# The q/k/v chunks copied out of PSUM by ScalarE before the short convolution

### What is the reference?

```python
proj = jnp.einsum("bld,de->ble", x, w_in)
...
qkv_c, qkv_state = causal_dwconv(qkv, qkv_prev, qkv_conv_w)   # width 4, per channel
qkv_c = jax.nn.silu(qkv_c)
q, k, v = jnp.split(qkv_c, 3, axis=-1)
...
o, s_final = gated_delta_rule(q, k, v, g, beta, s0)
...
mixed = jnp.concatenate([out_conv, out_dn, out_mem], axis=-1)
h = jnp.einsum("ble,ed->bld", mixed, w_out)
y = layer_norm(DEEPNORM_ALPHA * x + h, ln_g, ln_b)
```

### What does the change do?

ScalarE copies each chunk with its history (up to 345 columns) from PSUM to one buffer `raw` in SBUF, and this copy gives the bank back. The start of the accumulator (tap 3) and taps 0 to 2 read `raw`. The copy waits for the last tap of the chunk before. The samples' convolution goes to an accumulator of its own, `accS`, six slots after the chunk, with its SiLU a slot later and with semaphores of its own.

```diff
-        accs = sb(dl2, [128, 940])
-        acc = [accs[:, 470 * i:470 * i + 470] for i in range(2)]
+        raw = sb(dl2, [128, 345])
+        accs = sb(dl2, [128, 684])
+        acc = [accs[:, 342 * i:342 * i + 342] for i in range(2)]
+        accS = sb(dl2, [128, 16, 8])
...
                 # TensorE, first matmul of a chunk
                                 if ci >= 2:
-                                    f = FROM[ci - 2]
                                     e.wait_ge(s_tap, ci - 1)
-                                    if f in CONVN:
-                                        e.wait_ge(s_cv, CONVN[f])
...
                 # ScalarE, one slot after the chunk's last matmul
-                            if CONVN[c] > 2:
-                                e.wait_ge(s_sil, sil(CONV_AT[CONVN[c] - 2]))
                             if c in OWNS:
                                 m = OWNS[c]
                                 if m > 1:
-                                    e.wait_ge(s_cv, CONVN[OWN_AT[m - 1]])
+                                    e.wait_ge(s_cvS, m - 1)
...
-                            e.activation(out=acc[CONVN[c] % 2][:, 0:w], in_=bk[:, 3:3 + w], func=AF.Copy, scale=...).then_inc(s_tap, 1)
+                            if CONVN[c] > 1:
+                                e.wait_ge(s_cv, CONVN[c] - 1)
+                            e.copy(out=raw[:, 0:3 + w], in_=bk[:, 0:3 + w]).then_inc(s_tap, 1)
+                            if CONVN[c] > 2:
+                                e.wait_ge(s_sil, sil(CONV_AT[CONVN[c] - 2]))
+                            e.wait_ge(s_tap, CI[c] + 1)
+                            e.activation(out=acc[CONVN[c] % 2][:, 0:w], in_=raw[:, 3:3 + w], func=AF.Copy, scale=...).then_inc(s_ac, 1)
...
+                        for c in P_END.get(prev(b, j, 7), []):
                             if c in OWNS:
-                                e.activation(out=(kTs, vTs, qTs)[x][:, h, :], in_=acc[CONVN[c] % 2][:, 342:470], func=AF.Silu).then_inc(s_sil, 1)
+                                e.wait_ge(s_cvS, OWNS[c])
+                                e.activation(out=(kTs, vTs, qTs)[c[1]][:, c[0] % 8, :], in_=accS[:].rearrange("p s l -> p (s l)"), func=AF.Silu).then_inc(s_silS, 1)
...
                 # VectorE
-                            e.wait_ge(s_tap, CI[c] + 1)
-                            if c in OWNS and qs[0] == 0:
-                                sv = av[:, 342:470].rearrange("p (s l) -> p s l", l=8)
-                                ...   (tap 3 and taps 0 to 2 of the samples)
+                            e.wait_ge(s_ac, CONVN[c])
                             for q in qs:
                                 o.wait()
-                                ins = e.scalar_tensor_tensor(out=av[:, 0:w], in0=bk[:, q:q + w], ...)
+                                ins = e.scalar_tensor_tensor(out=av[:, 0:w], in0=raw[:, q:q + w], ...)
...
+                        for c in P_END.get(prev(b, j, 6), []):
+                            if c not in OWNS:
+                                continue
+                            ...
+                            e.wait_ge(s_pre, m)
+                            if m > 1:
+                                e.wait_ge(s_silS, m - 1)
+                            o.inc(e.tensor_scalar(out=accS[:], in0=pres[:, :, 3:11], scalar1=cw[3], scalar2=None, op0=ALU.mult))
+                            for q in range(3):
+                                o.wait()
+                                ins = e.scalar_tensor_tensor(out=accS[:], in0=pres[:, :, q:q + 8], scalar=cw[q], in1=accS[:], op0=ALU.mult, op1=ALU.add)
+                                ...
```

More of the change, by code:

```diff
@@ L273, in build_nc @@
         vT = [sb(dl2, [128, 1024], BF) for _ in range(2)]
-        accs = sb(dl2, [128, 940])
-        acc = [accs[:, 470 * i:470 * i + 470] for i in range(2)]
+        raw = sb(dl2, [128, 345])
+        accs = sb(dl2, [128, 684])
+        acc = [accs[:, 342 * i:342 * i + 342] for i in range(2)]
+        s_ac = sem("s_pac")
         kvst = [accs[:, 256 * i:256 * i + 256] for i in range(2)]
@@ L280, in build_nc @@
         pres = sb(dl2, [128, 16, 11])
+        accS = sb(dl2, [128, 16, 8])
+        s_cvS, s_silS = sem("s_pcvS"), sem("s_psilS")
         hist = [sb(dl2, [128, 3, 48]) for _ in range(2)]
@@ L411, in build_nc @@
                         OWN_AT[OWNS[c]] = c
-        FROM = {ci: c for c, ci in CI.items()}
         def sil(c):
-            return CONVN[c] + sum(1 for d in OWNS if CONVN[d] <= CONVN[c])
+            return CONVN[c]
         SQR = {}
@@ L712, in _ @@
                             if n == 16:
-                                e.wait_ge(s_sil, sil((15, 2, 2)))
+                                e.wait_ge(s_silS, 24)
                             else:
@@ L860, in _ @@
                                 e.copy(out=ost[h % 2][:, kind_of(c), 48:51], in_=bk[:, 340:343]).then_inc(s_pre, 1)
-                            e.activation(out=acc[CONVN[c] % 2][:, 0:w], in_=bk[:, 3:3 + w], func=AF.Copy, scale=pv[:, PV_QW + 4 * fc + 3:PV_QW + 4 * fc + 4]).then_inc(s_tap, 1)
+                            if CONVN[c] > 1:
[4 more added lines that the diff above has]
+                            e.wait_ge(s_tap, CI[c] + 1)
+                            e.activation(out=acc[CONVN[c] % 2][:, 0:w], in_=raw[:, 3:3 + w], func=AF.Copy, scale=pv[:, PV_QW + 4 * fc + 3:PV_QW + 4 * fc + 4]).then_inc(s_ac, 1)
                         n, t, h = b, j // 3, b % 8
@@ L1083, in _ @@
                                 continue
-                            bk, av, w, fc = psb[CI[c] % 2], acc[CONVN[c] % 2], CH3[jj][1], 8 * kind_of(c) + n % 8
-                            e.wait_ge(s_tap, CI[c] + 1)
-                            if c in OWNS and qs[0] == 0:
-                                sv = av[:, 342:470].rearrange("p (s l) -> p s l", l=8)
[L1088 to L1091, removed]
+                            av, w, fc = acc[CONVN[c] % 2], CH3[jj][1], 8 * kind_of(c) + n % 8
+                            e.wait_ge(s_ac, CONVN[c])
                             for q in qs:
                                 o.wait()
-                                ins = e.scalar_tensor_tensor(out=av[:, 0:w], in0=bk[:, q:q + w], scalar=pv[:, PV_QW + 4 * fc + q:PV_QW + 4 * fc + q + 1], in1=av[:, 0:w], op0=ALU.mult, op1=ALU.add)
+                                ins = e.scalar_tensor_tensor(out=av[:, 0:w], in0=raw[:, q:q + w], scalar=pv[:, PV_QW + 4 * fc + q:PV_QW + 4 * fc + q + 1], in1=av[:, 0:w], op0=ALU.mult, op1=ALU.add)
                                 if q < 2:
@@ L1098, in _ @@
                                     ins.then_inc(s_cv, 1)
+                        for c in P_END.get(prev(b, j, 6), []):
+                            if c not in OWNS:
+                                continue
+                            m, fc = OWNS[c], 8 * kind_of(c) + c[0] % 8
+                            cw = [pv[:, PV_QW + 4 * fc + q:PV_QW + 4 * fc + q + 1] for q in range(4)]
+                            e.wait_ge(s_pre, m)
[5 more added lines that the diff above has]
+                                ins = e.scalar_tensor_tensor(out=accS[:], in0=pres[:, :, q:q + 8], scalar=cw[q], in1=accS[:], op0=ALU.mult, op1=ALU.add)
+                                if q == 2:
+                                    ins.then_inc(s_cvS, 1)
+                                else:
+                                    o.inc(ins)
                         if slot(b, j) in C_GLU:
```

### What did one profiled run look like?

One profiled execution on the slowest core, in us unless ns is written; L12 is line 12 of the kernel. 1 busy time (PEld: TensorE's weight loads), 2 busy tenths in 40 slices (PEclk: granted clock), 3 DMA queues, 4 the chain that ended last, 5 costly groups with the idle time before them and its releaser, 6 DMA issues. The chain is left out here.

```text
span 1386.1 us, 32632 instructions; the slowest of 8 cores (1378.6 to 1386.1 us)
## 1 busy us (share of the span) xinstructions
PE 1082.6 (78%) x11260; PEld 643.7 (46%) x11260; DVE 877.5 (63%) x1616; ACT 570.5 (41%) x1228; POOL 606.3 (44%) x662
## 2 busy tenths in 40 slices
PE   1677877886887798868787888878966788689994
PEld 0445554553554465444454555545654444344442
DVE  0245478878868948787867667575452255557777
ACT  0344543443444445434444354443432365333333
POOL 2132167767756824646432414234141001336654
PEclk9778997997897999989999999999997989799998
DMA  9961231130131133211122222322256937977763
GB/s 144 160 98 17 54 49 17 25 64 17 23 52 30 33 53 55 44 23 38 32 43 42 38 38 47 54 45 38 47 93 115 172 66 141 189 218 244 243 217 118
DMA packets 54000, 112.15 MB, mean 81 GB/s; under 512 B 21056, under 2 KB 33728, under 8 KB 51008
## 3 DMA queue, kind: packets, MB, share of 16 engines
q0 software_dynamic: 21648, 66.79, 29.7%
q1 hardware_dynamic: 32192, 43.28, 10.5%
HBM read 156.38 MB, written 21.07 MB: 128 GB/s over the span
## 5 line engine op out<-in xcount | busy, mean ns | idle before, releaser
L651 PE MATMUL ps<-t 128*128 128x345 bf16 (+3 forms) x2496 | 499.7, 344 | 88.7 <-DVE t L1094 49.6
L651 PEld LDWEIGHTS ps<-t 128*128 128x128 bf16 x2496 | 233.7, 103 | 236.3 <-issue 101.7
L1094 DVE SCALAR_TENSOR_TENSOR t<-ps,t 128x342 f32<-128x342 f32 (+1 forms) x360 | 204.8, 569 | 80.3 <-ACT t L861 63.4
L1129 DVE SCALAR_TENSOR_TENSOR t<-t 128x1024 f32<-128x1024 f32 x120 | 164.0, 1367 | 4.7
L210 POOL DMA_DIRECT2D t<-w_blk x76 | 46.0, 606 | 247.7 <-PE ps L651 162.9
L869 ACT CAST t<-t 128x128 bf16<-128x128 f32 x128 | 38.3, 299 | 233.6 <-DVE t L1012 233.3
L1566 PE MATMUL ps<-t 128*128 128x512 bf16 x576 | 131.4, 382 | 3.7 <-DVE t L1751 3.6
L1253 POOL TENSOR_TENSOR t<-t 128x342 bf16<-128x342 bf16 (+1 forms) x72 | 57.7, 801 | 143.8 <-ACT t L885 127.6
L1273 POOL TENSOR_SCALAR t<-t 128x128 f32<-128x128 f32 x120 | 108.3, 902 | 12.8 <-POOL t L1275 11.1
L866 ACT ACTIVATE t<-ps,t 128x128 bf16<-128x128 f32 x128 | 47.2, 369 | 158.0 <-PE ps L615 158.0
L1012 DVE SCALAR_TENSOR_TENSOR t<-t,ps 128x128 f32<-128x128 f32 x128 | 44.0, 344 | 89.6 <-PE ps L618 88.9
(11 more groups left out here) (255 smaller groups left out, 2024.7 us busy)
## 6 DMA issues: line engine op xcount, KB each, us to landing
t<-w_blk POOLq DMA_DIRECT2D x76, 512.0 KB, 6.0
t<-xres SPq DMA_DIRECT2D x18, 512.0 KB, 5.5
t<-sdelta SPq DMA_DIRECT2D x16, 512.0 KB, 7.7
odelta_s<-t SPq DMA_DIRECT2D x16, 512.0 KB, 5.0
y<-t SPq DMA_DIRECT2D x8, 1024.0 KB, 4.6
t<-w_out POOLq DMA_DIRECT2D x3, 2048.0 KB, 27.1
t<-xo POOLq DMA_DIRECT2D x2, 2364.0 KB, 68.1
t<-ck POOLq DMA_DIRECT2D x4, 1024.0 KB, 10.6
```

Source lines behind the costliest of these rows:

```text
L651: ins = e.matmul(out=psb[ci % 2][:, 0:n_], lhsT=wt(w)[:, k, :], rhs=m[:, k, c0:c0 + n_], start=k == 0, stop=k == 15)
L1094: ins = e.scalar_tensor_tensor(out=av[:, 0:w], in0=bk[:, q:q + w], scalar=pv[:, PV_QW + 4 * fc + q:PV_QW + 4 * fc + q + 1], in1=av[:, 0:w] ...
L1129: o.inc(e.scalar_tensor_tensor(out=hv, in0=src, scalar=cw, in1=hv, op0=ALU.mult, op1=ALU.add))
```

### What were the times without the change?

| | busy, us | share of the span |
|---|---|---|
| TensorE matmul (PE) | 1082.6 | 78% |
| VectorE (DVE) | 877.5 | 63% |
| ScalarE (ACT) | 570.5 | 41% |
| GpSimd (POOL) | 606.3 | 44% |

### Faster or slower?

Slower: a run takes 4.8% more time than it did.

The changed kernel takes 1459.83 us against 1392.0 us: 1.0484 times as long, 95% interval 1.0459 to 1.0510, so 67.8 us slower. The forecast was 1379 us.

A forecast was written before the change was run, and what follows sets the result against it. A ring of in-order engines, TensorE closest to the bound: its 49.6 us wait yields about 17 us after give-back, less some 5 us of copies, leaving 12 us: 1391.5 to about 1379 us, range 1357 to 1399 us.

The forecast's parts named there:

- The taps do not get cheaper: VectorE's taps: both sources cost about 1.05 ns an element and some 215 ns fixed, so VectorE keeps all its work.
- TensorE's 49.6 us of wait for a PSUM bank: Before the projection matmuls (line 651), 33 waits for VectorE's third tap; most of the 49.6 us was to go.
- the next thing that VectorE delivers: Where TensorE would stop instead: the residual of line 1007 or, through ScalarE, the state of line 869.
- two thirds given back: Share of TensorE's gain lost again where VectorE is fullest: 49.6 to about 17 us.
- early release: PSUM bank freed after one ScalarE copy, a slot or so earlier, with the sample convolution out of that path.
- 66 us of copies: 120 added copies on ScalarE, priced at 0.548 us each, 66 us in all.
- the state's chain: ScalarE's new copies stand ahead of the state's copies in program order; some 5 us of copying should fall there.
- strongest way to the other side: ScalarE waits for the one buffer, delaying the state's copies; TensorE's wait returns elsewhere: about 1413 us; slower had chance 0.21.

### Why was the prediction wrong?

The main cause of the measured outcome: the taps of the short convolution, moved from PSUM to a copy in SBUF, read two SBUF tensors each and so are held up by GpSimd. With that alone changed, taps from an SBUF buffer, no copy and the bank given back as before, the kernel took 1431.95 against 1392.87 us, +39.1 of the 67.8 us that the whole change cost.

- "The taps do not get cheaper" is the step that failed: it left out that they get dearer. The forecast set the median from SBUF (1285 ns for 1024 elements) beside the one from PSUM (571 ns for 342), found the same rate and gave the taps no cost at all. The median stayed (574 ns); the mean went from 569 to 693 ns, 44 us over 360 taps. The sign was in the profile before: the wide taps of the other convolution, which read two SBUF tensors, had a median of 1285 ns but a mean of 1367 and a maximum of 2462, while the taps from PSUM never passed 577. The stall is GpSimd's: a tap that began at 832.08 us under a GpSimd instruction ended 0.37 us after that one, 1.80 us long. Of the 360 taps, 120 began under a GpSimd instruction that ran on for more than 0.22 us, and they carry 43.1 us of the excess; of the other 240, all but two took at most 0.58 us. The Trainium skill has the rule (SBUF — State Buffer, Who interferes with whom): a VectorE instruction with two SBUF inputs contends with a GpSimd instruction that reads SBUF, and one with at most one does not, outside the two-port modes. The trace agrees: 119 taps from PSUM began under a GpSimd instruction before, and none took over 0.58 us.
- Most of TensorE's 49.6 us of wait for a PSUM bank was to go, with a third of the gain kept: the wait went, and nothing was kept. With TensorE made to wait for the last tap again, the changed kernel took 1462.08 against 1459.83 us, no difference. The forecast named the cause itself: VectorE is fuller than TensorE, and TensorE stops at the next thing that VectorE delivers. Its share of two thirds given back was a guess and here should have been all. That holds in the changed kernel; a free early release beside taps at their old length was not run.
- Of the 66 us of copies some 5 us were to fall on the state's chain: mis-sized, and the path was another. The copy with its wait, added to the kernel before and read by nobody, cost 18.1 us. The copies take 53.7 us, not 66, but ScalarE waited 66.8 us for the last tap of the chunk before, as the forecast's strongest way to the other side had it. The state's copies, which it expected to be held up, did not keep TensorE waiting longer (34.1 against 35.6 us); the wait for the bank grew (57.4 against 49.6 us).
- The samples' late convolution was counted only as part of the early release. Alone it makes the kernel 9.4 us faster (ratio 0.9926, 0.9904 to 0.9947). With it, TensorE's wait for the bank is 31.9 us in place of 49.6, since the samples' four instructions no longer stand ahead of the taps that give the bank back.

So the forecast's way to a slower kernel, one buffer and a ScalarE that waits for it, was at work but was not the main cause: a second buffer gave 15.3 us back, and the copy with its wait cost 18.1 us, where the moved taps cost 39.1.

The parts by themselves are +39.1, +18.1 and -9.4, together 47.8 us; 20 us more appear when they stand together, and their cause is open. Two buffers in turn took the changed kernel from 1459.83 to 1444.53 us, but this gain may as well belong to the 18.1 us of the copy alone, which had one buffer too: ScalarE's wait for the last tap was 66.8 us there and 53.3 us in the changed kernel, so longer taps did not make it longer. What grew in the changed kernel is VectorE's wait for the start of the accumulator, which stands behind the copy: 111.2 us against 63.4 before (77.6 with the copy alone, 77.9 with the late samples alone, 54.8 with the taps alone, 106.3 with two buffers). No run sets a price on it. TensorE's clock is lower as well: 0.893 of full speed granted to the slowest core against 0.913 before, and 19.9 of the 69.6 us by which its span grew are matmul time (18.8 of 44.3 us with the taps moved alone, at 0.899). Whether the lower clock only follows the waits or adds to them is open.

### What carries over to other kernels?

Before moving a VectorE operand from PSUM to SBUF, count the SBUF tensors that the instruction will read; if they become two and GpSimd is busy (here 44% of the span), price it by the mean and the maximum of an instruction of that kind in the trace, not by the median. The long GpSimd instructions matter most: 56 of the 360 taps stood behind three groups of them and carried 39.7 of the 43.1 us. Giving a buffer back sooner is worth only what its consumer can use (nothing here): where the engine that makes TensorE wait is itself the fullest, take work off that engine first, or out from in front of the release (9.4 us here). If an in-order engine fills a staging buffer, look at what it waits for: here a second buffer was worth 15.3 us.

### What did the runs show of the hardware?

- Of the 83 taps that began under a GpSimd instruction and took over 0.6 us, 74 end 0.36 to 0.38 us after it, where an undisturbed tap takes 0.57 us: about 0.2 us of its time passes during the hold. Behind the GpSimd scalar multiplies of 128 elements (line 1292) the seven held taps end 0.12 to 0.13 us after.
- GpSimd pays too: eight of its 72 squares of 342 or 340 bf16 elements began under a tap from SBUF and took 1.00 to 1.03 us against a median of 0.757. Their mean goes from 801 to 909 ns, but the longest ones, up to 1.80 us, began under the wide taps, as those of up to 1.83 us did before.
- Tap 3 on ScalarE, a copy with a scale of its own per partition, takes 580 ns from SBUF and 548 ns from PSUM at the median; the plain copy of three more elements from PSUM takes 448 ns.
